# Routing scores by fp32 products on the turned residual stream, and a gated block that turns x between the halves of its projection

## The chip, the cores and the metric

The kernel runs on one core of one Trainium2 chip. The metric is the device time of one execution in microseconds (us), and the reference point is the median of three runs. One further execution was taken by the hardware profiler; all rows below come from it. Engines: PE is TensorE's matmul, PEld its weight load, DVE is VectorE, ACT is ScalarE, POOL is GpSimd, SP is SyncE, which here only issues DMAs.

## The reference

Two layers work on x of 256 tokens by 1024 columns, all in float32. Each layer has a mixer (attention, recurrence, short convolution), a channel mixer (dense in layer 0, experts in layer 1) and a gated per-layer embedding:

```python
x = x + rms_norm(y, g_mix_post[i])              # y: the mixer's output
h = rms_norm(x, g_ffn_pre[i])
# layer 1: moe_swiglu(h, ...)
logits = jnp.einsum('bsd,de->bse', h, router)   # router 1024 x 8
top_val, top_idx = lax.top_k(logits, 2)
top_w = jax.nn.softmax(top_val, axis=-1)
# 8 experts, d_ff 3584, weighted by top_w; then x = x + rms_norm(y, g_ffn_post[i])
gate = jax.nn.sigmoid(rms_norm(x, ple_g_in[i]) @ ple_w_gate[i])
e = (p[i] @ ple_w_proj[i]) * gate               # p[i]: 256 x 256
x = x + rms_norm(e, ple_g_post[i])
```

`rms_norm(x, g)` is x times a number per token (`rstd`) times a gain per column.

## The kernel before

Large products are made of three float32r products: each operand is split into a high part and the rest, and `mm3` (L1537 to L1539) adds hi·hi, hi·lo and lo·hi. Weights stream in units of 128 x 2048 (1 MB): SP loads them into a ring of six `raw` buffers, ACT writes `w_hi` (`split`, L468), DVE writes `w_lo` (L855), PE multiplies. There are two pairs of `w_hi`/`w_lo`, so each unit's split is made while PE works on the unit before it. The order of every engine is written out by hand, with semaphores between them.

Around a norm the chain is: ACT squares x (`x_square`, L477, four halves of 128 x 512), DVE adds the sums (`x_variance`, L861), POOL takes the power (`root`, L1501), DVE scales x to `xn` (`normalise`, L867), PE turns `xn` in 16 pieces of 128 x 128 (L1611), ACT and DVE write `hT_hi` (L499) and `hT_lo` (L886) in 8 tiles each, with the gain in the same instruction. x itself is written by `update` (L909) in four halves: token tile 0 or 1, columns low or high. `gain` is L903. Where PE has nothing to do, `keep_awake` (L1595) gives it bf16 products whose result is not used.

Three places matter here.

**Gated block, layer 0 and layer 1** (`ple`). PE makes the projection of p, 24 products into banks 4 to 7, in the order kx, then token tile 1 and 0; then the norm of x (`pre_norm(i, 2)`); then the product with `ple_w_gate`, four units. In layer 1 the second token tile's banks hold the expert output, so the product for tile 0 waits until all four `gain`s have read it. ACT makes its four squares before `hT_hi`. The sigmoid reads the gate's product.

**Routing** (layer 1, after the mixer). The whole norm with `hT_hi` and `hT_lo` is made. The router is split too (L833, L1229), and 24 products with `hT` as the moving operand (128 x 256) give logits as 8 rows, which are copied (L1285), turned back (L1891) and copied (L1287). Then come the top two by `max` and `max_index` (L1289 to L1296), the exponential (L838), the ranks by products with a triangle of ones (L1899 to L1903), the table (L1317, L1319), and `select` (L1337), which builds the 0/1 matrix `sel`. Meanwhile DVE multiplies `xn` by the gain row (`scale_tokens`, L1225), and ACT and DVE split it into `xn_hi` (L729) and `xn_lo` (L1344). `gather` (L1916) multiplies these with `sel`; ACT (L734) and DVE (L1350) evacuate the gathered tokens of a pair of experts in four steps j.

**Clearing.** POOL sets `yacc` to zero after the norm's roots (L1511) and `ye_hi`, `ye_lo`, `selct` once the logits are there (L1514).

`xn` is the first 2048 columns of `arena`; `ps` are the eight PSUM banks.

## Time and profile before

| | us |
|---|---|
| median of 3 runs (2050.11 to 2051.12) | 2050.9 |
| the profiled execution's own time | 2049.46 |
| its span | 2047.7 |
| outside the span in that execution | 1.76 |

| stretch of the span | us | length |
|---|---|---|
| gated block, layer 0: last product of the dense part to first product of the gate | 579.69 to 590.00 | 10.31 |
| routing: last product of mixer 1 to first product of expert 0 | 987.77 to 1018.07 | 30.30 |
| gated block, layer 1: last expert sum to first product of the gate | 2000.64 to 2015.79 | 15.15 |

PE is busy 1996.1 us, 97% of the span, DVE 1570.9, ACT 1335.2, POOL 28.9. The mean granted clock of TensorE is 0.996 of full. A timeline row gives start, duration, engine, line, operation, tiles, count, and in brackets how long the engine was idle before it and for whom.

### The profile page before, as it was taken

To read this page: it belongs to the slowest core of one execution; us is meant where nothing else is said; L and a number is where in the kernel's file an instruction comes from. 1 tells how busy PE (TensorE), PEld (TensorE's weight loads), DVE (VectorE), ACT (ScalarE), POOL (GpSimd) and SP (SyncE) were. 2 spreads that over 40 slices of the span, in tenths; PEclk is the share of its full clock that TensorE was granted. 3 is DMA by queue.
4 is the path that set the end of the run, shared out by engine and by line. 5 is a ranking of instruction groups with operands and counts; after the bars stand their busy time and mean duration, and the time that the engine had idled before them with its cause. 6 is when DMAs were issued, how large, how long until landed. Compare 5 with 4: busy or idle time off the path is not lost.

```text
span 2047.7 us, 31540 instructions
## 1 busy us (share of the span) xinstructions
PE 1996.1 (97%) x11826; PEld 1761.8 (86%) x11840; DVE 1570.9 (77%) x1680; ACT 1335.2 (65%) x1486; POOL 28.9 (1%) x41
## 2 busy tenths in 40 slices
PE   7999999999999999999899999999999999999997
PEld 7999999899979999999688888888888888888885
DVE  5658655644474667655799999999999999999995
ACT  5745444534465655454588787887778877787874
POOL 0000000000000000000100000000000000000000
PEclk9999999999999999999999999999999999999999
DMA  8545445455554545436399999999999999999990
GB/s 284 184 155 191 130 135 189 155 186 193 177 195 133 196 141 175 140 131 205 107 353 375 347 366 354 369 369 353 353 355 378 365 354 361 348 377 360 360 341 32
DMA packets 264540, 525.69 MB, mean 257 GB/s; under 512 B 9940, under 2 KB 12756, under 8 KB 264404
## 3 DMA queue, kind: packets, MB, share of 16 engines
q1 hardware_dynamic: 260948, 518.02, 72.1%
q10 hardware_dynamic: 3456, 5.80, 1.0%
q8 instruction: 92, 1.51, 0.3%
q14 instruction: 44, 0.36, 0.0%
HBM read 521.16 MB, written 1.05 MB: 255 GB/s over the span
## 4 chain that ended last, share of the span: by engine, by line
PE 92%; DVE 4%; ACT 1%; issue 1%; POOL 1%; DMA 0%; DVEq 0%; POOLq 0%; ACTq 0%; SPq 0%
PE ps L1537 28%; PE ps L1539 28%; PE ps L1538 28%; PE ps L1993 1%; DVE w_lo L855 1%; PE ps L1916 1%; PE ps L1725 1%; PE ps L1702 1%; ACT w_hi L468 1%; PE ps L1642 1%; POOL small L1501 1%; DVE hT_lo L886 0%; PE ps L1646 0%; DVE arena L867 0%; PE ps L1945 0%
## 5 line engine op out<-in xcount | busy, mean ns | idle before, releaser
L855 DVE TENSOR_TENSOR w_lo<-raw,w_hi 128x1024 fp32r<-128x1024 f32 x982 | 1177.0, 1222 | 302.2 <-ACT w_hi L468 252.2
L468 ACT ACTIVATE w_hi<-raw 128x1024 fp32r<-128x1024 f32 x982 | 1027.0, 1061 | 320.0 <-PE ps L1539 312.1
L1537 PE MATMUL ps<-hT_hi,w_hi 128*128 128x256 f32 x1632 | 466.6, 286 | 10.3 <-DVE hT_lo L886 6.2
L1539 PE MATMUL ps<-hT_hi,w_lo 128*128 128x256 f32 x1632 | 462.8, 284 | 0.0
L1538 PE MATMUL ps<-hT_lo,w_hi 128*128 128x256 f32 x1632 | 462.8, 284 | 0.0
L1537 PE MATMUL ps<-w_hi,moe 128*128 128x512 f32 x896 | 352.6, 394 | 0.0
L1539 PE MATMUL ps<-w_hi,moe 128*128 128x512 f32 x896 | 349.3, 390 | 0.0
L1538 PE MATMUL ps<-w_lo,moe 128*128 128x512 f32 x896 | 349.0, 389 | 0.0
L1537 PEld LDWEIGHTS ps<-hT_hi,w_hi 128*128 128x128 f32 x1632 | 314.2, 193 | 13.3 <-issue 7.5
L1538 PEld LDWEIGHTS ps<-hT_lo,w_hi 128*128 128x128 f32 x1632 | 314.3, 193 | 0.7 <-issue 0.5
L1539 PEld LDWEIGHTS ps<-hT_hi,w_lo 128*128 128x128 f32 x1632 | 314.1, 192 | 0.0
L1537 PE MATMUL ps<-w_hi,br_hi 128*128 128x512 f32 x616 | 241.3, 392 | 2.5 <-DVE arena L903 2.5
L1538 PE MATMUL ps<-w_lo,br_hi 128*128 128x512 f32 x616 | 240.4, 390 | 0.0
L1539 PE MATMUL ps<-w_hi,br_lo 128*128 128x512 f32 x616 | 240.2, 390 | 0.0
L1539 PEld LDWEIGHTS ps<-w_hi,moe 128*128 128x128 f32 x896 | 168.2, 188 | 35.7
L1537 PEld LDWEIGHTS ps<-w_hi,moe 128*128 128x128 f32 x896 | 168.3, 188 | 33.7
L1538 PEld LDWEIGHTS ps<-w_lo,moe 128*128 128x128 f32 x896 | 168.4, 188 | 33.4
L616 ACT ACTIVATE arena<-ps 128x1024 f32<-128x1024 f32 x34 | 51.8, 1524 | 153.1 <-PE ps L1539 153.1
L1537 PEld LDWEIGHTS ps<-w_hi,br_hi 128*128 128x128 f32 x616 | 116.0, 188 | 26.5 <-DVE arena L903 2.9
L1539 PEld LDWEIGHTS ps<-w_hi,br_lo 128*128 128x128 f32 x616 | 116.0, 188 | 24.4
L1538 PEld LDWEIGHTS ps<-w_lo,br_hi 128*128 128x128 f32 x616 | 116.1, 188 | 23.6
L1537 PE MATMUL ps<-w_hi,hT_hi 128*128 128x512 f32 x160 | 62.7, 392 | 4.4 <-DVE hT_lo L886 4.4
(251 smaller groups left out, 1656.5 us busy)
## 6 DMA issues: line engine op xcount, KB each, us to landing
raw<-in_moe_w_gate_dram SPq DMA_DIRECT2D x112, 1024.0 KB, 6.4
raw<-in_moe_w_up_dram SPq DMA_DIRECT2D x112, 1024.0 KB, 6.5
raw<-in_moe_w_down_dram SPq DMA_DIRECT2D x112, 1024.0 KB, 6.2
raw<-in_w_in_dram SPq DMA_DIRECT2D x92, 1024.0 KB, 5.1
raw<-in_w_branch_dram SPq DMA_DIRECT2D x12, 1024.0 KB, 5.1
raw<-in_dense_w_gate_dram SPq DMA_DIRECT2D x11, 1024.0 KB, 5.2
raw<-in_dense_w_up_dram SPq DMA_DIRECT2D x11, 1024.0 KB, 5.2
raw<-in_dense_w_down_dram SPq DMA_DIRECT2D x11, 1024.0 KB, 5.2
```

The source lines that it names most:

```text
L468: act.activation(w_hi[:, k % NSPL, cols], raw[:, k % RING, cols], ACT.Copy).then_inc(hi_ready, 1)
L616: act.activation(dst, src, ACT.Silu if name == "gate" else ACT.Copy).then_inc(evac_act, 1)
L855: dve.tensor_tensor(w_lo[:, k % NSPL, cols], raw[:, k % RING, cols], w_hi[:, k % NSPL, cols].bitcast(F32), ALU.subtract).then_inc(lo_ready, 1)
L1501: pool.tensor_tensor(small[:, dst:dst + 1], small[:, src:src + 1], minus_half[:, 0:1], ALU.pow)\
L1537: pe.matmul(o, l_hi, r_hi_, start=start, stop=False, skip_group_check=True)
L1538: pe.matmul(o, l_hi, r_lo_, start=False, stop=False, skip_group_check=True)
L1539: return pe.matmul(o, l_lo, r_hi_, start=False, stop=True, skip_group_check=True)
L1642: pe.matmul(ps[:, 2048 + P * j:2048 + P * j + P], hL[:, cols], h1[:, cols], start=True, stop=True, skip_group_check=True)
L1702: ins = pe.matmul(o, A[f"av{grp}"][:, 512 * t + HD * hh:512 * t + HD * hh + HD], aPT[:, 512 * q + P * j:512 * q + P * j + P], start=(j == ...
L1725: ins = pe.matmul(o, qT, kT, start=False, stop=True, skip_group_check=True)
L1916: ins = pe.matmul(o, part[:, DM * t + P * k:DM * t + P * k + P], sel[:, t, :], start=(a == 0 and t == 0 and part is xn_hi), stop=(t == NT ...
L1993: ins = pe.transpose(bank(6)[:, P * f:P * f + P], hid[:, P * f:P * f + P], ident)
```

## The change

In routing the norm, the split router and the 24 products go. PE turns x itself (not scaled) by halves of a token tile as `update` writes them (`turn`), ACT copies the low half of the turned columns to SBUF and DVE the high half (`low_half`, `high_half`), and 16 plain fp32 products with 8 moving columns, the turned x as the stationary operand, give the logits as 128 x 8 (`score`). The router times its gain stands ready in `rg` (loaded by SP's queue during mixer 1). `rstd` is applied when DVE reads the logits. `xn_hi` and `xn_lo` are made from x with `rstd` as scale, `xn_lo` after the top-two step; the gain of a column goes into the evacuation of the gather, which becomes two instructions for each j instead of one, and the first gather uses four banks instead of two. `p_split(1)` moves behind the table. POOL's clearing moves into mixer 1.

In both gated blocks PE makes the projection of token tile 1, turns x itself, and makes the projection of tile 0 while ACT and DVE write `hT`. The squares follow in the middle of the weight splits, and `rstd` is the scale of the sigmoid. `TURN`, `XN_BEFORE` and `R_DIFF` only keep the semaphore counts in step.

```diff
+        def gather_bank(j, first):
+            return bank((2, 3, 6, 5)[j] if first else 2 + j % 2).rearrange("p (k e s) -> p k e s", k=2, e=2)
+        def turned_x(t, h):
+            return bank(2 * t + h)
+        def logits(t):
+            return bank(4 + 2 * t)[:, 0:NE]
...
+                if i:
+                    sp.dma_start(rg[:, :, :], io["moe_router"][0].rearrange("(k p) e -> p k e", p=P))\
+                      .then_inc(rout_loaded, 16)
...
+            def low_half(t):
+                act.wait_ge(r_turned, 2 * t + 1)
+                act.activation(xT[:, t, 0:4, :].rearrange("p k s -> p (k s)"), turned_x(t, 0), ACT.Copy)\
+                   .then_inc(r_low, 1)
...
                 for t in range(NT):
-                    a = slice(DM * t, DM * t + DM)
-                    act.wait_ge(xn_scaled, t + 1)
-                    act.activation(xn_hi[:, a], xn[:, a], ACT.Copy).then_inc(xn_hi_ready, 1)
...
+                    act.wait_ge(rstd_ready, NT * 4 + t + 1)
+                    act.activation(xn_hi[:, DM * t:DM * t + DM], x[:, t, :], ACT.Copy, scale=small[:, 8 + t:9 + t])\
+                       .then_inc(xn_hi_ready, 1)
...
+            def route():
+                x_square(4, 0, 0)
+                low_half(0)
+                x_square(4, 0, 1)
+                x_square(4, 1, 0)
+                low_half(1)
+                x_square(4, 1, 1)
+                gain_load(1, 1)
+                split_tokens()
+                p_split(1)
+                act.wait_ge(r_step, R_DIFF)
+                act.activation(rt[:, RT_EX:RT_EX + 16], rt[:, RT_DF:RT_DF + 16], ACT.Exp).then_inc(r_exp, 1)
...
+                for a in range(2):
+                    ins = act.activation(gathered_slots(xg_hi, b, 2 * j + a), gather_bank(j, first)[:, a], ACT.Identity,
+                                         scale=token_gain(2 * j + a))
+                ins.then_inc(e_xhi, 1)
...
-                    act.activation(half(sig, t, j), y_dense(t, j), ACT.Sigmoid).then_inc(pl_sig, 1)
+                    act.wait_ge(rstd_ready, NT * n + t + 1)
+                    act.activation(half(sig, t, j), y_dense(t, j), ACT.Sigmoid, scale=small[:, 8 + t:9 + t])\
+                       .then_inc(pl_sig, 1)
...
                 for u in range(2, U_PLE):
                     split(turns, k + u)
+                    if u == 2:
+                        pre_norm(i, 2)
...
-                dve.wait_ge(rstd_ready, NT * n + 1)
-                normalise(n, 0, 0, DM)
-                x_variance(n, 1)
-                dve.wait_ge(rstd_ready, NT * n + 2)
-                normalise(n, 1, 0, 512)
-                normalise(n, 1, 512, DM)
+                if m < 2:
+                    dve.wait_ge(rstd_ready, NT * n + 1)
...
+                if i:
+                    high_half(0)
                 x_variance(n + 1, 0)
...
-                x_variance(n + 1, 0)
                 update(n, 1, 1, 4)
...
+                    if i and u == U_OUT + 1:
+                        router_weights()
...
-            def scale_tokens():
-                dve.wait_ge(hT_hi_ready, 5 * KT)
-                dve.wait_ge(gfull_loaded, 16)
-                for t in range(NT):
-                    a = xn[:, DM * t:DM * t + DM]
-                    dve.tensor_tensor(a, a, gfull, ALU.mult).then_inc(xn_scaled, 1)
...
+                dve.wait_ge(rout_loaded, 16)
+                g = prm[:, R_FFN + KT:R_FFN + 2 * KT].rearrange("p (k a) -> p k a", a=1)
+                dve.tensor_tensor(rg[:, :, :], rg[:, :, :], g.to_broadcast([P, KT, NE]), ALU.mult).then_inc(rg_ready, 1)
...
+            def high_half(t):
+                dve.wait_ge(r_turned, 2 * t + 2)
+                dve.tensor_copy(xT[:, t, 4:8, :].rearrange("p k s -> p (k s)"), turned_x(t, 1)).then_inc(r_high, 1)
...
+                x_variance(4, 1)
+                high_half(1)
                 step(dve.memset(rt[:, RT_TAB:RT_TAB + 4 * TAB], -1.0))
-                split_tokens()
-                dve.wait_ge(r_log, 1)
...
+                    dve.wait_ge(r_log, t + 1)
+                    one = dve.tensor_scalar(rt[:, RT_LG + NE * t:RT_LG + NE * t + NE], logits(t), small[:, 8 + t:9 + t],
+                                            None, ALU.mult)
...
                 assert n == R_DIFF
+                split_tokens()
...
                 dve.tensor_copy(nsw_i[:, :], rt[:, RT_PL + 1:RT_PL + 2]).then_inc(sweeps_ready, 1)
+                p_split(1)
...
+                for a in range(2):
+                    k = 2 * j + a
+                    ins = dve.scalar_tensor_tensor(out=gathered_slots(xg_lo, b, k), in0=gather_bank(j, first)[:, a],
+                                                   scalar=token_gain(k), in1=gathered_slots(xg_hi, b, k).bitcast(F32),
+                                                   op0=ALU.mult, op1=ALU.subtract)
+                ins.then_inc(e_xlo, 1)
...
+                split(0, base + 1, [0])
                 for j in range(4):
-                    gathered(0, 1, j)
+                    gathered(0, 1, j, True)
+                split(0, base + 1, [1])
...
+                    if u == 2:
+                        for t in range(NT):
+                            x_variance(n, t)
...
-                    if n == 4:
-                        pool.memset(yacc, 0.0).then_inc(e_acc, 1)
-                        pool.wait_ge(r_log, 1)
-                        for a in (ye_hi, ye_lo, selct):
-                            pool.memset(a.bitcast(F32), 0.0).then_inc(e_ylo, 1)
-                        pool.memset(comb[:, :], 0.0).then_inc(e_ylo, 1)
...
                             pool.wait_ge(at_v, NH * DEPTH)
-                            pool.memset(rout, 0.0).then_inc(rout_zeroed, 1)
+                            pool.memset(yacc, 0.0).then_inc(e_acc, 1)
+                            pool.wait_ge(mg, 4 * DEPTH)
+                            for a in (ye_hi, ye_lo, selct):
+                                pool.memset(a.bitcast(F32), 0.0).then_inc(e_ylo, 1)
+                            pool.memset(comb[:, :], 0.0).then_inc(e_ylo, 1)
...
-                    pe.wait_ge(post_gain, 4 * (n - 1) + 1)
-                    keep_awake(0, 3 if i == 0 else 6)
+                    if i == 0:
+                        pe.wait_ge(post_gain, 4 * n)
+                    else:
+                        keep_awake(0, 4)
                 for t in range(NT):
                     for k in range(KT):
...
+                        if m == 2:
+                            if k % 4 == 0:
+                                pe.wait_ge(x_ready, 4 * (n - 1) + 2 * t + k // 4 + 1)
...
+                        a = x_flat if m == 2 else xn
                         ins = pe.transpose(h_turned(m, k)[:, P * t:P * t + P],
-                                           xn[:, DM * t + P * k:DM * t + P * k + P], ident)
+                                           a[:, DM * t + P * k:DM * t + P * k + P], ident)
...
                 pe.wait_ge(p_loaded, 64 * (i + 1))
-                keep_awake(0, 9)
+                if i == 0:
+                    keep_awake(0, 9)
...
-                    ins = mm3(bank(4)[:, 0:S], r_hi[:, cols], r_lo[:, cols], hT_hi[:, k, :], hT_lo[:, k, :],
-                              start=(k == 0))
...
-                for t in range(NT):
-                    ins = pe.transpose(bank(5)[:, NE * t:NE * t + NE], logT[:, P * t:P * t + P],
-                                       cst[0:NE, C_ID:C_ID + NE])
...
+                def turn(t, h):
+                    pe.wait_ge(x_ready, 4 * 3 + 2 * t + h + 1)
+                    for k in range(4 * h, 4 * h + 4):
+                        ins = pe.transpose(turned_x(t, h)[:, P * (k % 4):P * (k % 4) + P],
+                                           x_flat[:, DM * t + P * k:DM * t + P * k + P], ident)
+                    ins.then_inc(r_turned, 1)
+                def score(t, h):
+                    if h:
+                        pe.wait_ge(r_high, t + 1)
+                    else:
+                        pe.wait_ge(r_low, t + 1)
+                    for k in range(4 * h, 4 * h + 4):
+                        ins = pe.matmul(logits(t), xT[:, t, k, :], rg[:, k, :], start=(k == 0), stop=(k == KT - 1))
+                    if h:
+                        ins.then_inc(r_log, 1)
+                keep_awake(0, 11)
+                turn(0, 0)
+                turn(0, 1)
+                pe.wait_ge(rg_ready, 1)
+                score(0, 0)
+                turn(1, 0)
+                score(0, 1)
+                turn(1, 1)
+                score(1, 0)
+                score(1, 1)
+                p_turn(1)
                 keep_awake(0, 9)
                 pe.wait_ge(r_step, R_DIFF)
...
+                    if first:
+                        pe.wait_ge(sweeps_ready, 1)
+                    else:
+                        pe.wait_ge(e_xlo, pair * 4 + (j - 1))
...
+                    if first:
+                        pe.wait_ge(p_lo, 2)
...
-                for kx in range(2):
-                    take(turns, k, kx)
-                    for t in (1, 0):
-                        if left and kx == 0 and t == 0:
-                            left()
+                def project(t):
+                    for kx in range(2):
                         for j in range(2):
                             ins = mm3(bank(4 + 2 * t + j), br_hi[:, 2, S * kx + P * t:S * kx + P * t + P],
                                       br_lo[:, 2, S * kx + P * t:S * kx + P * t + P],
                                       wh[:, kx, 512 * j:512 * j + 512], wl[:, kx, 512 * j:512 * j + 512],
                                       start=(kx == 0))
-                    ins.then_inc(part_used, 1)
+                        if t == 0:
+                            ins.then_inc(part_used, 1)
+                pe.wait_ge(p_lo, i + 1)
+                for kx in range(2):
+                    take(turns, k, kx)
+                project(1)
                 pre_norm(i, 2)
+                if i:
+                    pe.wait_ge(post_gain, 4 * 5)
+                project(0)
```

PE, gated block of layer 0, from the projection's last product to the first of the gate (`br_hi` holds the split p, `cst` the identity). Before:

```order
L1537 MATMUL ps<-w_hi,br_hi 128x512
L1538 MATMUL ps<-w_lo,br_hi 128x512
L1539 MATMUL ps<-w_hi,br_lo 128x512
L1595 MATMUL ps<-maskb,identb 128x512 x3
L1611 MATMUL ps<-cst,arena 128x128 x16
L1537 MATMUL ps<-w_hi,hT_hi 128x512
```

After:

```order
L1576 MATMUL ps<-w_hi,br_hi 128x512
L1577 MATMUL ps<-w_lo,br_hi 128x512
L1578 MATMUL ps<-w_hi,br_lo 128x512
L1656 MATMUL ps<-cst,x 128x128 x16
L1576 MATMUL ps<-w_hi,br_hi 128x512
```

Twelve of the 24 projection products now stand behind the 16 turns, which read `x`, not the scaled copy in `arena`, and the three bf16 products are gone.

PE, from the end of mixer 1 to the ranks. Before:

```order
L1595 MATMUL ps<-maskb,identb 128x512 x9
L1807 MATMUL ps<-cst,arena 128x128 x4
L1595 MATMUL ps<-maskb,identb 128x512 x8
L1611 MATMUL ps<-cst,arena 128x128 x16
L1537 MATMUL ps<-hT_hi,br_hi 128x256
L1538 MATMUL ps<-hT_lo,br_hi 128x256
L1539 MATMUL ps<-hT_hi,br_lo 128x256
```

After:

```order
L1634 MATMUL ps<-maskb,identb 128x512 x11
L1931 MATMUL ps<-cst,x 128x128 x8
L1941 MATMUL ps<-rg,arena 128x8 x4
L1931 MATMUL ps<-cst,x 128x128 x4
L1941 MATMUL ps<-rg,arena 128x8 x4
L1931 MATMUL ps<-cst,x 128x128 x4
L1941 MATMUL ps<-rg,arena 128x8 x8
L1853 MATMUL ps<-cst,arena 128x128 x4
L1634 MATMUL ps<-maskb,identb 128x512 x9
L1961 MATMUL ps<-arena,cst 128x8
```

Turns and products of 8 columns alternate, the turns of p (L1807, now L1853) stand behind the logits, and the second group of bf16 products is gone.

DVE, from the last updates of x to the top two. Before:

```order
L909 SCALAR_TENSOR_TENSOR x<-arena,small,x 128x512
L867 TENSOR_SCALAR arena<-x,small 128x1024
L861 TENSOR_SCALAR small<-small 128x1
L867 TENSOR_SCALAR arena<-x,small 128x512 x2
L1229 TENSOR_TENSOR br_lo<-arena,br_hi 128x1024
L1234 TENSOR_TENSOR br_lo<-ps,br_hi 128x512
L886 SCALAR_TENSOR_TENSOR hT_lo<-ps,prm,hT_hi 128x256 x8
L1225 TENSOR_TENSOR arena<-arena 128x1024 x2
L1282 MEMSET arena 128x72
L1344 TENSOR_TENSOR moe<-arena,moe 128x1024 x2
L1285 COPY arena<-ps 8x256
L1287 COPY arena<-ps 128x16
```

After:

```order
L1256 COPY arena<-ps 128x512
L885 TENSOR_SCALAR small<-small 128x1
L934 SCALAR_TENSOR_TENSOR x<-arena,small,x 128x512
L885 TENSOR_SCALAR small<-small 128x1
L1256 COPY arena<-ps 128x512
L1310 MEMSET arena 128x72
L1314 TENSOR_SCALAR arena<-ps,small 128x8 x2
L1322 MAX arena<-arena 128x8 x2
```

Between the last update and the logits one copy of 128 x 512 is left. The two `moe` instructions (now L1379) stand behind the top two, ahead of the first use of the exponential (L1335).

## Rows read from the trace of the kernel before

**Rows 1.** What PE waited for: us in all, times, longest

```profile
PE ps L1537 <- DVE hT_lo L886: 14.7, 6, 4.2
PE ps L1611 <- DVE arena L867: 13.8, 7, 8.8
```

**Rows 2.** Three stretches: length, busy us (count) by engine, granted clock, DMA

```profile
579.69:590.00 10.31, 7.95 (x44) 6.34 (x43) 9.07 (x18) 8.23 (x20) 2.09 (x3) 1.00 0.35 114
987.77:1018.07 30.30, 20.78 (x125) 15.37 (x127) 25.88 (x65) 15.29 (x29) 6.42 (x9) 0.89 0.21 69
2000.64:2015.79 15.15, 10.51 (x47) 7.71 (x46) 8.89 (x20) 6.76 (x22) 2.64 (x4) 0.89 0.09 35
```

**Rows 3.** Timeline, gated block of layer 0: start, us, engine, line, operation

```profile
582.50 0.74 DVE L909 SCALAR_TENSOR_TENSOR x<-arena,small,x 128x512 f32<-128x512 f32 x1
586.02 2.35 DVE L855 TENSOR_TENSOR w_lo<-raw,w_hi 128x1024 fp32r<-128x1024 f32 x2
588.29 3.22 DVE L886 SCALAR_TENSOR_TENSOR hT_lo<-ps,prm,hT_hi 128x256 fp32r<-128x256 f32 x8
```

**Rows 4.** Timeline, gated block of layer 1

```profile
2001.78 0.39 PE L1539 MATMUL ps<-w_hi,br_lo 128*128 128x512 f32 x1
2004.64 0.73 PE L1537 MATMUL ps<-w_hi,br_hi 128*128 128x512 f32 x1 [2.47 <-DVE arena L903]
2005.51 0.74 DVE L909 SCALAR_TENSOR_TENSOR x<-arena,small,x 128x512 f32<-128x512 f32 x1
2011.77 1.91 PE L1611 MATMUL ps<-cst,arena 128*128 128x128 f32 x16
2013.13 3.03 ACT L499 ACTIVATE hT_hi<-ps,prm 128x256 fp32r<-128x256 f32 x8 [6.12 <-PE ps L1611]
```

**Rows 5.** Timeline, routing

```profile
990.17 1.89 PE L1595 MATMUL ps<-maskb,identb 128*128 128x512 bf16 x8
991.08 0.74 DVE L909 SCALAR_TENSOR_TENSOR x<-arena,small,x 128x512 f32<-128x512 f32 x1
993.81 2.39 DVE L867 TENSOR_SCALAR arena<-x,small 128x512 f32<-128x512 f32 x2 [0.66 <-POOL small L1501]
1006.82 0.24 DVE L1289 MAX8 arena<-arena 128x8 f32<-128x8 f32 x2
1008.84 0.39 PE L1899 MATMUL ps<-arena,cst 128*128 128x8 f32 x2 [0.22 <-DVE arena L1296]
1009.13 0.17 DVE L1301 TENSOR_TENSOR arena<-arena 128x16 f32<-128x16 f32 x1 [0.35 <-ACT arena L838]
1009.75 0.37 PE L1903 MATMUL ps<-arena,cst 128*128 128x8 f32 x2
1010.24 0.17 DVE L1310 SCALAR_TENSOR_TENSOR arena<-ps,arena 128x16 f32<-128x16 f32 x1 [0.52 <-PE ps L1903]
1012.49 2.15 PE L1916 MATMUL ps<-hT_hi,moe 128*128 128x256 f32 x16 [0.62 <-DVE hT_hi L1337]
```

**Rows 6.** Groups by shape: busy us, mean ns of one | idle before them

```profile
L734 ACT ACTIVATE moe<-ps 128x512 fp32r<-128x512 f32 x20 | 12.0, 600 | 5.6 <-PE ps L1916 4.8 <-PE ps L1922 0.8
L1111 DVE COPY arena<-ps 128x512 f32<-128x512 f32 x8 | 5.5, 687 | 1.3 <-PE ps L1736 1.3
L1425 DVE SCALAR_TENSOR_TENSOR hT_lo<-ps,cslot,hT_hi 128x1024 fp32r<-128x1024 f32 x2 | 2.6, 1284 | 0.5 <-ACT hT_hi L775 0.5
L477 ACT ACTIVATE arena<-x 128x512 f32<-128x512 f32 x24 | 15.1, 628 | 10.3 <-DVE x L909 5.4 <-DMA x<-in_x_dram 4.3
```

**Rows 7.** The line of w_lo: ns minimum/median/maximum of all 982

```profile
L855 DVE TENSOR_TENSOR w_lo<-raw,w_hi x982: 1200/1225/1228, 12.9 to 2028.1; 128x1024 fp32r<-128x1024 f32 x197
```

**Rows 8.** Stretches around falls of the clock, columns as in rows 2

```profile
617.90:622.40 4.50, 2.19 (x16) 1.71 (x16) 2.74 (x7) 2.19 (x8) 1.50 (x2) 1.00 0.00 0
992.06:997.80 5.74, 2.18 (x16) 1.71 (x16) 4.87 (x6) 3.36 (x8) 2.48 (x3) 1.00 0.25 93
1001.10:1004.60 3.50, 3.48 (x16) 3.49 (x17) 3.46 (x5) 2.28 (x3) 0.00 (x0) 0.50 0.00 0
```

108 lines of the change are left out of this document (41 added, 67 removed).

## The prediction, made before the changed kernel was run

> **What bounds the kernel now.** I read the page's busy shares first: PE is busy 97% of the span, so only time in which PE waits or works at nothing useful can be won. The list of PE's waits comes next. It has two large lines, 14.7 us for `hT_lo` and 13.8 us for the scaled `xn` [rows 1], both in norms. Then I cut the span where PE's useful products stop and start again: 10.31 us at the gated block of layer 0, 30.30 us at routing, 15.15 us at the gated block of layer 1 [rows 2]. In all three DVE is the engine most in use after PE, and at routing (9.07, 25.88 and 8.89 us busy), and PE's own busy time includes bf16 products that only fill. The sum below is made for these three stretches. Everything else is untouched, or has cover.
>
> A wide product (128 x 512 moving) takes 0.228 us: the first six of the last gated block start at 2000.64 and the sixth at 2001.78 [rows 2, 4]. So 12 of them take 2.73 us. A turn takes about 0.11 us: 16 in 1.91 with 0.17 of pipeline end [rows 4].
>
> **Gated block, layer 0.** Now: 24 products (5.45 us), three fillers, 16 turns, then 2.3 us of waiting for `hT_lo`. After: 12 products end at 579.69 + 2.73 = 582.4. PE turns x of tile 0 (written by then), then tile 1, whose last half is written at 583.24 [rows 3], or 583.1 with the small `x_variance` gone from ahead of it. The turns end at 584.1, the other 12 products at 586.9. On DVE the pair of weight subtractions (2.35 us) [rows 3] follows `update` directly, to 585.5, then 8 tiles of `hT_lo` at 3.22/8 = 0.40 us; four of them, which is what the first gate unit waits for, are there at 587.2. `hT_hi` (3.03 us for 8 [rows 4]) starts at about 583.8 and is ahead. The gate starts at 587.2, not 590.0: **-2.8 us**. What is late next is DVE, by 0.3 us against PE; so the 1.6 us of `normalise` that go count once, and turning x early without the projection behind it would give nearly the same.
>
> **Gated block, layer 1.** Now PE makes six products, idles 2.47 us until the last `gain`, makes the 18 others from 2004.64, partly at half rate (the first takes 0.73 us), and turns from 2011.77 [rows 4]. After: 12 products to 2003.4, four fillers to 2004.2, turns of tile 0 to 2005.1, of tile 1 behind its halves. The last is written at 2006.25 [rows 4], some 0.1 earlier without the `x_variance`, so the turns end at 2006.7 and the other 12 products at 2009.4. ACT makes the first four `hT_hi` from 2006.0 to 2007.5, DVE the first four `hT_lo` by 2008.4: hidden, with 1.0 us to spare. The gate starts at 2009.4, not 2015.79: **-6.4 us**. If PE worked at half rate there, the 12 products would take 5.1 us and the gain would be 4.0.
>
> In both blocks the four squares now stand between ACT's weight splits. They take 4 x 0.63 us [rows 6] and a short read of each sum, together some 3.3 us. A unit of the gate lasts 5.45 us and its split 2.1 us on ACT and 2.35 on DVE [rows 3], so the next unit's `w_lo` is ready some 2.5 us before PE wants it. Without that cover it would cost up to 3.3 us a block.
>
> **Routing.** PE's last product of the mixer starts to leave at 987.77. Eleven fillers at 0.21 us (8 in 1.89 less the end, [rows 5]) last to 990.1. Two groups of four turns end at 991.05. A product with an 8-column operand takes (1009.75 - 1008.84)/4 = 0.23 us [rows 5]: it has the same 128 x 128 fp32 stationary and 8 moving columns as the 16 new ones, so this is a near price and not a bound; 16 take 3.6 us. ACT's copy of 128 x 512 takes 0.60 and DVE's 0.69 [rows 6]. Walking through the hand-offs (0.1 us each): the first scores run 991.5 to 992.4, turns to 992.8, scores to 993.7, turns to 994.2 (the last half of x was written at 991.82 [rows 5]; behind `high_half(0)` and a wait for ACT's second square it is written near 993.1, still in time), scores to 995.1. The last four need `high_half(1)`, which stands on DVE behind `x_variance(4, 1)` and so behind ACT's fourth square; it is done at 995.3. Scores end at 996.3, `max` starts at 996.8, where it started at 1006.82 [rows 5]. That is 10.0 us earlier: the normalisation (with an L867 pair of 2.39 us), the router's `w_lo`, 8 `hT_lo`, the gain row and `xn_lo` are all gone from ahead of it.
>
> From `max` to the ranks' first product 2.02 us pass [rows 5]: 998.85. Here the change puts back what it took away: the two `xn_lo` of 128 x 1024, 1.28 us each by the nearest row [rows 6], between 1.22 (a subtraction without scale [rows 7]) and 1.28. DVE goes on at 1001.35. From L1301 to the gather's first product it is 3.36 us, less 0.52 us of waiting for ranks [rows 5], which PE will have made long before: 2.84. The gather starts at 1004.2 instead of 1012.49. With four banks it doesn't stop between j=1 and j=2: 32 products at 0.134 us (16 in 2.15) and four turns are 4.8 us, where it took 1018.07 - 1012.49 = 5.58. Its two evacuations per j cost 0.8 us on each engine instead of 0.6 to 0.7, but PE's first unit needs only j=0 and 1, and DVE starts on them at once. Expert 0 starts at 1009.0: -9.1 us at full clock.
>
> **The clock.** From 990.1 to about 997 PE has no wide product, only turns and 8-column products. In the trace the clock fell at 997.8, when PE had done nothing but 16 turns for 5.74 us since 992.06. It stayed at 1.00 over 4.50 us with 16 turns from 617.90 [rows 8]. The new stretch of 6.9 us is longer than both, so I take it that the clock falls to 1.2 GHz near 995.8. The last scores then take up to 0.9 us more, the turns of p 0.4, and of the nine fillers that follow nearly all run at half rate (0.43 us), as full rate came back 3.5 us after work resumed at 1001.1 [rows 8]. The ranks are then done at 1003.1 and not 1000.0, and they take the place of DVE's chain (which is at the same point at 1002.8). Gather at 1005.3: routing gives **-8.0 us** instead of -9.1.
>
> The Trainium skill (TensorE: Matmul & The Clock Gate, Part 4: PE-mode transpose) says that turns don't count as activity for the clock. The stretch at 617.90 speaks against it: 16 turns and nothing else for 4.50 us, and the clock stayed at 1.00. Its rule is the third rival below.
>
> **Hidden, at nothing.** POOL's clearing, part of its 6.42 us in the routing stretch [rows 2], moves beside mixer 1's weight subtractions. L855 never took more than 1.228 us in 982 [rows 7], though POOL cleared `attT` beside it, so I take 0. The router's DMA is 32 KB on SP's queue some six units ahead of its use. The gather's evacuation in the later pairs adds 0.15 us a step to DVE, about four steps in three pairs; DVE had idle time there and PE waited for neither. Bounds together: 0 to +1.5 us.
>
> **Sum:** -2.8 - 6.4 - 8.0 = -17.2 us. Against the profiled execution's 2049.46 that is 2032.3. The median before is 1.4 us above that execution, so I forecast 2050.9 - 17.2 = **2033.7 us**.
>
> **Rivals.**
> 1. The clock holds through the scores. For it: 8-column products keep PE's instruction queue as busy as wide ones do. Against it: few columns stream. Then routing gives 9.1: 2032.6 us.
> 2. The select is late for PE: the eight fillers ahead of the gather end at about 1001.8 in rival 1 (1004.6 in the forecast), and the gather comes at 1004.2. An idle time of 2.47 us was followed by half rate [rows 4]. The gather is then 1.8 us slower: 2034.4 from rival 1, 2035.5 from the forecast.
> 3. The clock falls 2.5 us after the last filler, at 992.6, since neither turns nor 8-column products hold it up. Then 12 to 16 scores take double, `max` starts near 1000.2, the ranks end near 1005.4, the gather starts near 1007.7: routing gives 5.6, in all -14.8: 2036.1 us. The Trainium skill's rule on transposes is this one.
> 4. The squares push the weight splits: up to 3.3 us in each block come back, 2040.3 us. Against it: 2.5 us of slack per unit.
> 5. The change doesn't do what it says in layer 0: DVE sets the end there before and after (its chain from the last `update` to the fourth `hT_lo`), and if the subtractions wait for their `w_hi`, the 2.8 us go: 2036.5 us.
> 6. Slower than before. The expert loop runs `sweeps` times, once if no expert has more than 128 tokens. The logits are now rounded otherwise; a token whose second and third scores agree to that rounding goes to another expert. If that takes an expert from 128 to 129 tokens, a second sweep is added: 2000.64 - 1018.07 = 982.6 us, 3016 us. It decides at 129 tokens, where the mean is 256 x 2 / 8 = 64. The trace shows one sweep.
>
> **How the numbers follow.** Forecast 0.43, rival 1 0.25, rival 2 0.09, rival 3 0.12, rival 4 0.04, rival 5 0.03, rival 6 0.01, other losses (0.02 of them above 17 us) 0.03. The range of eight in ten takes in the forecast, rivals 1 to 3 and the +1.5 of the hidden parts, and 2 us below for hand-offs shorter than I assume: 2030.5 to 2038.5. A measurement of this kernel can tell about 0.2% (4 us) from no change: faster 0.96, same 0.01, slower 0.03.
>
> **What would show it.** In the profile after: the gate of layer 0 starts 7.5 us after the dense part's last product, that of layer 1 8.8 us after the last expert sum, expert 0 21 to 22 us after the mixer; `max` 9 to 10 us after the mixer's last product; the wait of PE for scaled `xn` has halved (three of the six norms still have it); half rate on the nine fillers. I am wrong if PE waits for `w_lo` in a gate, if the scores cost more than 0.23 us at full clock, or if the gather waits for `xn_lo`.

## The result, and the profile after

The changed kernel took 2029.72 us (median of four executions, 2029.42 to 2031.92), the kernel before 2050.77: ratio 0.990, 95% interval 0.9883 to 0.9917. The forecast was 2033.7 us, with a range from 2030.5 to 2038.5, so the time came out 0.8 us under the range. The profiled execution took 2029.66 us, 19.8 less than the one before. One execution of a kernel below (2191.6 us, mean granted clock 0.85, where all others have 0.993 or more) ran in a slow state and is left out of every figure.

First the busy time of each engine over the span (page), then what PE waited for (us in all, times, longest):

```profile
PE 1991.0 (98%) x11822; PEld 1758.5 (87%) x11835; DVE 1563.4 (77%) x1683; ACT 1336.8 (66%) x1499; POOL 27.0 (1%) x40
```

```profile
PE ps L1656 <- DVE arena L891: 11.1, 5, 8.7
PE ps L1576 <- DVE hT_lo L911: 6.2, 3, 3.5
PE ps L2059 <- DVE arena L1437: 2.3, 8, 0.3
```

The line of `hT_lo` was 14.7 and that of the scaled `xn` 13.8 [rows 1]. Of the 11.1 us that are left for `xn`, 8.7 are the kernel's first norm and belong to no part of the change. The three stretches of [rows 2], in the same view (length, busy time by engine, granted clock, DMA share):

```profile
579.09:586.42 7.33, 7.33 (x42) 6.02 (x40) 7.20 (x13) 5.83 (x13) 0.55 (x1) 1.00 0.24 84
984.30:1004.64 20.34, 18.94 (x126) 14.22 (x127) 16.62 (x54) 13.02 (x25) 2.22 (x4) 0.92 0.24 79
1987.24:1996.02 8.78, 8.46 (x45) 6.49 (x44) 7.70 (x17) 4.63 (x15) 1.10 (x2) 1.00 0.00 0
```

| stretch | before | forecast | after | won |
|---|---|---|---|---|
| gated block, layer 0 | 10.31 | 7.5 | 7.33 | 3.0 |
| routing | 30.30 | 22.3 | 20.34 | 10.0 |
| gated block, layer 1 | 15.15 | 8.8 | 8.78 | 6.4 |
| the rest of the span | | 0 | | 0.5 |

The rest is mixer 0, which ended 0.6 us earlier although nothing in it changed (below), less 0.1 elsewhere. The experts took 982.60 us, before 982.57.

Routing on PE (timeline: start, duration, engine, line, operation, count, idle time before it and for whom):

```profile
984.53 2.32 PE L1634 MATMUL ps<-maskb,identb 128*128 128x512 bf16 x10
986.69 1.04 PE L1931 MATMUL ps<-cst,x 128*128 128x128 f32 x8
988.07 1.03 PE L1941 MATMUL ps<-rg,arena 128*128 128x8 f32 x8 [0.34 <-ACT arena L739]
...
990.71 2.08 PE L1941 MATMUL ps<-rg,arena 128*128 128x8 f32 x16
992.65 0.65 PE L1853 MATMUL ps<-cst,arena 128*128 128x128 f32 x4
993.53 3.39 PE L1634 MATMUL ps<-maskb,identb 128*128 128x512 bf16 x8 [0.22 <-issue]
...
1000.38 4.07 PE L1981 MATMUL ps<-hT_hi,moe 128*128 128x256 f32 x32 [0.70 <-DVE hT_hi L1372]
1004.28 0.60 PE L1989 MATMUL ps<-cst,hT_hi 128*128 128x128 f32 x4
```

The scores stand where the forecast put them, and each fp32 product (two rows of the trace) costs 0.225 us. Half rate shows only in the fillers of 993.53. What DVE did meanwhile:

```profile
993.17 0.24 DVE L1322 MAX8 arena<-arena 128x8 f32<-128x8 f32 x2
995.12 2.48 DVE L1379 SCALAR_TENSOR_TENSOR moe<-x,small,moe 128x1024 fp32r<-128x1024 f32 x2
998.12 0.17 DVE L1344 SCALAR_TENSOR_TENSOR arena<-ps,arena 128x16 f32<-128x16 f32 x1
```

L1344 is the first to read the ranks (PE had them by 997.9), and it waited for nothing: `xn_lo` covered the slow fillers. In this execution the fall of the clock cost nothing.

### The profile page after: what moved, and what is told of

Read it like the earlier page. It is cut to its first block, busy times and chain, and to the rows that moved or that the text cites. A ratio compares the mean times of both kernels' runs of the same rounds, so it can differ in the third digit from the quotient of the medians.

```text
span 2027.9 us, 31552 instructions
## 1 busy us (share of the span) xinstructions
PE 1991.0 (98%) x11822; PEld 1758.5 (87%) x11835; DVE 1563.4 (77%) x1683; ACT 1336.8 (66%) x1499; POOL 27.0 (1%) x40
## 4 chain that ended last, share of the span: by engine, by line
PE 94%; DVE 2%; ACT 1%; issue 1%; POOL 1%; DMA 0%; DVEq 0%; POOLq 0%; SPq 0%; ACTq 0%
PE ps L1576 29%; PE ps L1578 29%; PE ps L1577 29%; PE ps L2059 1%; PE ps L1981 1%; PE ps L1770 1%; PE ps L1747 1%; ACT w_hi L479 1%; PE ps L1687 1%; DVE w_lo L879 1%; PE ps L1691 0%; PE ps L1656 0%; POOL small L1543 0%; PE ps L2013 0%; PE ps L2012 0%
```

## The experiments

All times are medians of the executions compared; "stretch" is the length of one of the three in the profiled execution of that kernel. The kernels of this section ran in four groups, each on one chip with the kernel before beside it. Its medians in them lie between 2050.35 and 2051.24 us, so a difference of times across groups is uncertain by up to 0.9 us. The changed kernel ran three times, so that its scatter is part of the result. In the diffs `-` and `+` are against the kernel named.

**The changed kernel, second and third time.**

> The changed kernel once more, unchanged. Theory: 2029.4 to 2029.8 us in most executions, ratio 0.9897; its profiled execution within 0.3 us of the median, the forecast's offset of 1.4 us between profiled execution and median was one execution's luck. The start of mixer 0 comes out 0.0 to 0.6 us away from the first profile of this kernel. Rival: the medians differ by 1.4 us from the profiled execution again, then the profiler takes something away.

> The changed kernel a third time, to see one more case. Theory: the routing stretch is between 20.3 and 24.3 us by where half rate falls; median 2030 to 2032, and the difference of the profiled execution to 2027.9 us of span is the half rate at the start plus that in routing. Rival: a stretch of 20.3 us and yet a time over 2031.

Measured: 2033.03 us (2030.15 to 2034.60), then 2030.29 (2029.85 to 2031.59). Together the twelve executions lie between 2029.4 and 2034.6, median 2030.3. The profiled executions differ in routing. Stretch, then the time at half rate, of the second:

```profile
984.72:1008.96 24.24, 23.54 (x125) 17.90 (x127) 16.63 (x54) 13.03 (x25) 2.22 (x4) 0.72 0.19 66
992.50:1006.20 13.70, 13.48 (x49) 9.32 (x50) 9.03 (x36) 5.41 (x8) 0.00 (x0) 0.50 0.04 13
```

and of the third:

```profile
984.86:1006.51 21.65, 20.68 (x127) 15.94 (x127) 16.63 (x54) 13.01 (x25) 2.22 (x4) 0.84 0.22 74
991.30:998.30 7.00, 7.00 (x30) 5.05 (x29) 4.50 (x20) 4.87 (x8) 0.55 (x1) 0.51 0.24 77
```

DVE has the same work in all three (16.62 or 16.63 us), PE is slower. Where the 3.9 us of the second went stands in its rows of DVE (timeline) and PE:

```profile
994.09 0.24 DVE L1322 MAX8 arena<-arena 128x8 f32<-128x8 f32 x2
1000.56 0.17 DVE L1344 SCALAR_TENSOR_TENSOR arena<-ps,arena 128x16 f32<-128x16 f32 x1 [1.54 <-PE ps L1965]
```

```profile
1003.31 5.46 PE L1981 MATMUL ps<-hT_hi,moe 128*128 128x256 f32 x32
```

The last scores cost 0.5 us more, the ranks 1.5 (now DVE waits for them), the fillers behind them 0.5, the gather 1.4. In the third only the scores are hit: `max` comes 10.1 us after the mixer instead of 8.9. The same code stands in four other kernels below, with stretches of 21.65 to 21.72. So 21.7 is the common case, 20.34 and 24.24 are one each of seven profiles, and the first profile was the lucky one. Profiled executions were not always near their median (2034.06 against 2033.03, 2031.59 against 2030.29).

**The gated blocks alone**, on the kernel before (`ple`, its squares, DVE's and POOL's part; routing untouched).

```diff
...
+                project(1)
                 pre_norm(i, 2)
+                if i:
+                    pe.wait_ge(post_gain, 4 * 5)
+                project(0)
```

> The kernel before with the two gated blocks changed and routing left alone. Theory (the three stretches are independent and the gain is their sum, 3.0 + 9.9 + 6.4): -9.4 us, about 2041.4 us, stretches 7.3 and 8.8 us long as in the changed kernel, routing 30.3. Rival (part of what routing seemed to give came from the earlier start that layer 0 gives, or the gated blocks interact with routing through the DMA ring): under -8 or over -11 us. If the drift of 0.6 us in mixer 0 belongs to the changed gated block it shows here too, with -10.0.

**Routing alone**: the changed kernel with the gated blocks as before.

```diff
...
-                project(1)
                 pre_norm(i, 2)
-                if i:
-                    pe.wait_ge(post_gain, 4 * 5)
-                project(0)
...
```

> The changed kernel with the two gated blocks as before. Theory: routing alone gives -9.9 us, about 2040.9 us, stretch of routing 20.3 us, gated blocks 10.3 and 15.2. Rival (the clock's fall costs what I charged for it, 1.1 us, and the other microsecond is drift): -8 to -9 us. Between the logits and the ranks DVE's xn_lo of 2.5 us is what the gather waits for, so the fall of the clock shows in PE's rows but not in the stretch.

Measured: the gated blocks alone 2041.23 us, ratio 0.9956 (0.9942 to 0.9970), stretches 7.33 and 8.78, as forecast; routing alone 2042.14 us, ratio 0.9959 (0.9945 to 0.9972), routing 21.65 where its theory had 20.3. That is -9.4 and -8.5 against 2050.59, together -17.8, where both together gave 20.5 (2030.3 against 2050.8, the middle of the medians of before). Each difference of medians is uncertain by about a microsecond, so the missing 2.7 us are not all shown. Both profiles have a piece of it outside the three stretches. In the profile of routing alone the wait ahead of the gate of layer 0, which that kernel still has, was followed by half rate (0.43 us a product):

```profile
589.13 0.50 PE L1572 MATMUL ps<-w_hi,hT_hi 128*128 128x512 f32 x1 [2.31 <-DVE hT_lo L909]
...
591.13 0.63 PE L1574 MATMUL ps<-w_hi,hT_lo 128*128 128x512 f32 x1
591.55 0.63 PE L1572 MATMUL ps<-w_hi,hT_hi 128*128 128x512 f32 x1
```

It is no part of the stretch and cost 1.7 us more. In the profile of the gated blocks alone PE waited for `w_lo` inside mixer 1, a wait that neither the profile before nor the first one after has there, and half rate followed:

```profile
757.89 0.36 PE L1542 MATMUL ps<-hT_hi,w_hi 128*128 128x256 f32 x1 [1.78 <-DVE w_lo L857]
```

```profile
759.20:762.70 3.50, 3.50 (x19) 3.50 (x19) 3.50 (x7) 2.71 (x4) 0.00 (x0) 0.51 0.77 257
```

From the gate of layer 0 to the end of mixer 1 this execution took 400.06 us, where before it was 397.77 and in the changed kernel 397.88. It was 1.6 us above its median, though, so this piece may be missing in the other four. In the profile of routing alone, on the other hand, the 18 products of layer 1's gated block ran at full clock:

```profile
1993.47:2007.04 13.57, 8.93 (x46) 6.56 (x46) 8.88 (x20) 6.76 (x22) 2.64 (x4) 1.00 0.11 39
```

The same code took 15.15 in [rows 2]. So 1.6 of the 6.4 us that the change won there is half rate that this code has in some executions only: in two of the three profiles with the old gated block of layer 1.

**POOL's clearing moved alone**, on the kernel before.

```diff
                     if n == 4:
-                        pool.memset(yacc, 0.0).then_inc(e_acc, 1)
...
                             pool.memset(rout, 0.0).then_inc(rout_zeroed, 1)
+                            pool.memset(yacc, 0.0).then_inc(e_acc, 1)
```

> The kernel before with one edit: POOL clears the expert accumulator during mixer 1 and not during the norm of routing. Theory (POOL and DVE get in each other's way: the two scalings of 128 x 512 took 2.39 us beside POOL's clearing of 1.8 us, 0.88 in the other norms): the pair takes 0.9 us and the kernel gains 1.5 us. Rival (the pair was long for another reason, such as the weight DMA or the ACT reads): no change, pair still over 2 us. If so, the clearing moved into mixer 1 in the changed kernel is free as I said.

Measured: 2049.45 us, ratio 0.9997 (0.9988 to 1.0006), too little for the times to tell. The trace tells it:

```profile
995.42 0.88 DVE L867 TENSOR_SCALAR arena<-x,small 128x512 f32<-128x512 f32 x2 [0.67 <-POOL small L1501]
```

```profile
989.38:1018.07 28.69, 20.66 (x125) 15.25 (x127) 24.28 (x65) 15.28 (x29) 4.66 (x8) 0.94 0.23 72
```

The pair took 0.88 us instead of 2.39, and the stretch is 1.6 shorter. POOL's clearing had held DVE's scaling up by 1.5 us. In the kernel before it ran from 993.72 to 995.53, and the first scaling, started at 993.81, took 2.00 us where the median of this line is 0.49:

```profile
993.72 1.81 POOL L1511 MEMSET arena<- 128x2048 f32 x1
```

Moved into mixer 1 it costs nothing that shows: the 1.81 us clearing meets one short subtraction of DVE there (0.42 us, as without it), and the shorter clearings (0.54 to 0.96 us) meet three of the weight subtractions. None of these 982 took longer than 1.233 us.

```profile
L879 DVE TENSOR_TENSOR w_lo<-raw,w_hi x982: 1205/1225/1233, 12.8 to 2008.2; 128x1024 fp32r<-128x1024 f32 x197
```

The Trainium skill (SBUF — State Buffer, Who interferes with whom) has both halves: a `tensor_scalar` of VectorE can take the port pair it shares with GpSimd, so one of the two blocks, while an instruction with two SBUF inputs only collides with a GpSimd instruction that reads. By that, 2.39 against 0.88 for the scalings and 1.22 as ever for the subtractions beside a clearing, which only writes, is what one would see; the trace agrees.

**Both halves of the projection ahead of the turns**, on the changed kernel.

```diff
                 project(1)
-                pre_norm(i, 2)
                 if i:
                     pe.wait_ge(post_gain, 4 * 5)
                 project(0)
+                pre_norm(i, 2)
```

> The changed kernel with both halves of the projection ahead of the turns in the two gated blocks, so x is turned unscaled but nothing of the projection stands behind the turns. By my sentence on layer 0 (turning x early without the projection behind it gives nearly the same, DVE being the bound): 0 to 0.5 us lost in layer 0. Theory after reading the profile of the changed kernel: DVE and PE are close to each other only while 12 products stand behind the turns; without them the turns end at the projection's end + 1.9 us and the fourth hT_lo comes some 2 us after that: layer 0 loses 2.0 us, layer 1 1.5 us, about +3.5 us on 2029.4 to 2034.6.

Measured: 2038.06 us (2037.68 to 2039.93), ratio 0.9935 (0.9921 to 0.9949).

```profile
579.58:588.98 9.40, 7.37 (x42) 6.13 (x40) 7.29 (x13) 5.17 (x12) 0.55 (x1) 1.00 0.41 145
1991.18:2002.95 11.77, 8.49 (x44) 6.37 (x44) 7.00 (x15) 3.92 (x14) 1.10 (x2) 1.00 0.00 0
```

```profile
588.98 0.50 PE L1576 MATMUL ps<-w_hi,hT_hi 128*128 128x512 f32 x1 [2.03 <-DVE hT_lo L911]
```

Layer 0 loses 2.1 us and layer 1 3.0, twice what I expected there (PE also waited 1.10 us for tile 0's banks). Another 1.7 are half rate behind the gate of layer 1. So the 12 products behind the turns are worth at least 5 us, the larger part of what the two blocks won. Without this cover the rest of the change (the unscaled x and the squares' new place) still gives 0.9 us in layer 0 (10.31 to 9.40) and 1.8 in layer 1 (13.57 at full clock to 11.77).

**The squares ahead of `hT_hi` again**, on the changed kernel.

```diff
-                    if u == 2:
-                        pre_norm(i, 2)
...
+            pre_norm(0, 2)
             split(0, U_MIX + U_DENSE + LEAD)
...
+            pre_norm(1, 2)
```

> The changed kernel with the four squares of the gated blocks put back ahead of ACT's hT_hi, out of the weight splits. It asks what the squares' place is worth. Theory: in layer 0 the squares (4 x 0.63 us and reads) fit before the turns end but for the last, so hT_hi starts 0.5 us late and the gate starts 0.0 to 0.5 us late; in layer 1 ACT has 1.0 us to spare and the same holds: 0 to +1.0 us in all. Rival (the squares between the weight splits cost something, as my fourth rival had it): faster than the changed kernel by up to 1 us.

Measured: 2033.35 us (2032.99 to 2033.59), ratio 0.9912 (0.9898 to 0.9925); layer 0 took 9.17, layer 1 8.80. DVE in this kernel, then DVE in the changed one:

```profile
584.59 2.36 DVE L879 TENSOR_TENSOR w_lo<-raw,w_hi 128x1024 fp32r<-128x1024 f32 x2 [1.74 <-ACT w_hi L479]
```

```profile
582.44 2.35 DVE L879 TENSOR_TENSOR w_lo<-raw,w_hi 128x1024 fp32r<-128x1024 f32 x2
```

The squares hold back ACT's split of the gate's first unit, DVE waits for it, and `hT_lo` comes behind. Their new place is worth 1.8 us in layer 0, nothing in layer 1. My fourth rival had the sign wrong.

**Where routing's time goes.** Five edits of the changed kernel.

Two wide products behind each of the first two groups of scores:

```diff
                 score(0, 0)
+                keep_awake(5, 2)
                 turn(1, 0)
                 score(0, 1)
+                keep_awake(5, 2)
```

> The changed kernel with four wide bf16 products put between the turns and the scores of routing, two behind the first scores and two behind the second. They cost 4 x 0.213 = 0.85 us of PE at full clock. Theory (the scatter of the changed kernel, 2029.4 to 2034.6, is the clock's fall in routing, which costs 0 to 4 us by where it falls): the clock holds through routing or falls later and shorter; the stretch is 21.2 us in every execution, the highest time comes under 2032.5 and the median near 2030.5. Rival (the scatter comes from elsewhere, the start of the kernel above all, or narrow products hold the clock as little with as without these four): scatter as before and the median 0.85 us higher, about 2031.9.

Measured: 2030.92 us, ratio 0.9902 (0.9887 to 0.9918), executions from 2030.2 to 2034.5. The stretch was 21.05 and half rate began right behind the scores, at 994.0. The scatter stayed, as the rival had it, but at a median a microsecond under its 2031.9: unclear, and no help.

One wide product ahead of every score product:

```diff
+                        keep_awake(5, 1)
                         ins = pe.matmul(logits(t), xT[:, t, k, :], rg[:, k, :], start=(k == 0), stop=(k == KT - 1))
```

> The changed kernel with one wide bf16 product ahead of each of the 16 score products. They cost 16 x 0.213 = 3.4 us of PE at full clock. Theory (it is the want of wide work during turns and scores that lets the clock fall, and that fall makes the scatter): full clock through the whole stretch of routing, 23.7 us long, executions at 2032.8 to 2034.4 with only the start's 1 to 1.5 us of scatter left. Rival (the clock falls there whatever PE does, or the scatter is from elsewhere): half rate in this stretch too, 25 us or longer, and executions 5 us apart.

Measured: 2033.15 us (2032.77 to 2033.91), ratio 0.9915 (0.9902 to 0.9929). The stretch up to the gather, and its rest:

```profile
985.00:1003.09 18.09, 15.54 (x107) 11.17 (x107) 12.73 (x46) 10.50 (x19) 2.22 (x4) 1.00 0.27 88
1003.09:1008.49 5.40, 5.40 (x33) 5.40 (x34) 3.75 (x8) 2.52 (x6) 0.00 (x0) 0.68 0.00 0
```

```profile
989.34 0.28 PE L1942 MATMUL ps<-rg,arena 128*128 128x8 f32 x2
989.48 0.38 PE L1634 MATMUL ps<-maskb,identb 128*128 128x512 bf16 x1
989.69 0.28 PE L1942 MATMUL ps<-rg,arena 128*128 128x8 f32 x2
```

The clock held through turns, scores and ranks, as the theory said, and the executions lie within 1.1 us. It fell in the gather, where the theory had full clock: the gather now comes behind an idle time of 2.21 us and took 1.5 us more. Filler and product together take 0.35 us (989.34 to 989.69), not 0.225 + 0.213: a score product beside a wide one costs 0.14. The stretch of 23.84 is near the 23.7 forecast only because the 1.4 us saved in the scores came back in the gather.

`xn_lo` of tile 0 between the two logit reads:

```diff
                         one.then_inc(r_step, 1)
+                        split_tokens([0])
...
-                split_tokens()
+                split_tokens([1])
```

> The changed kernel with the rest of token tile 0 (xn_lo, 1.24 us) made by DVE between the reads of the two logit blocks, where it idled 0.88 us. Theory A (DVE's chain from the logits to the select sets the time of the gather at full clock): -0.9 us, gather 0.9 us earlier, if the ranks come in time. Theory B (the clock's fall delays PE's fillers and the ranks behind them, which xn_lo has covered so far): the ranks become what DVE waits for and only 0.2 us or nothing is left.

Measured: 2030.63 us (2028.74 to 2033.78), ratio 0.9894 (0.9879 to 0.9909); stretch 21.65, and DVE now waits for the ranks:

```profile
1002.21 0.17 DVE L1345 SCALAR_TENSOR_TENSOR arena<-ps,arena 128x16 f32<-128x16 f32 x1 [1.11 <-PE ps L1966]
```

Theory B in this execution. It took 2033.78 us, the most of the four; 2.6 of these are in mixer 1, where PE waited 2.22 us for `w_lo` at 757.96 and half rate followed. The fastest execution, 0.7 us under the changed kernel's fastest, would fit A where the clock falls late, but has no profile: this is not shown.

No fillers ahead of the ranks:

```diff
                 p_turn(1)
-                keep_awake(0, 9)
```

> The changed kernel without the nine fillers ahead of the ranks' products. Theory: the ranks are earlier (1.5 us where the fillers ran at half rate), which frees nothing as xn_lo is what the select waits for; but the clock comes back later, since only the eight fillers behind the ranks are wide: gather at half rate for part or all of its 4.07 us, +0.7 to +2.7 us where that is so, median 2031 to 2033. Rival (the fillers ahead of the ranks do nothing for the clock): the same as the changed kernel, 2030 to 2031.

Measured: 2030.38 us, ratio 0.9901 (0.9886 to 0.9916), stretch 21.60. The gather ran partly at half rate (4.67 us), as expected, yet the time is the rival's: the nine fillers are worth nothing that can be measured.

The first turns in the middle of the fillers:

```diff
-                keep_awake(0, 11)
+                keep_awake(0, 4)
                 turn(0, 0)
+                keep_awake(4, 6)
                 turn(0, 1)
```

> The changed kernel with routing's first turns (tile 0, low half, written 1.4 us before PE turns it now) moved into the middle of the fillers ahead of them, ten fillers in all instead of eleven. Theory (PE's chain of turns and scores sets the time of the logits, and it starts with a copy by ACT that could run during the fillers): the scores end 0.7 us earlier, -0.7 us. Rival (update of the last half of x, by DVE behind ACT's squares, sets the end): 0 to -0.2 us.

Measured: 2029.87 us (2028.71 to 2031.06), ratio 0.9896 (0.9880 to 0.9911), stretch 19.75. `max` came 8.28 us after the mixer instead of 8.87: 0.6 of the 0.7.

The last three together, with five fillers ahead of the ranks:

```diff
                 p_turn(1)
-                keep_awake(0, 9)
+                keep_awake(0, 5)
```

> The changed kernel with three edits in routing: the first turns in the middle of the fillers, xn_lo of tile 0 between the two logit reads, and five fillers ahead of the ranks instead of nine. Theory: at full clock the first gives -0.6 us (stretch 19.75 in its profile against 20.34) and the second -0.9; the third costs nothing and makes the ranks come in time at half rate. Stretch 18.9 to 19.2 us where the clock falls late, median 1.3 us under the changed kernel's, about 2029.6. Rival (with fewer wide products the clock stays low for longer and the gather runs at half rate, 5.4 us instead of 4.07): no gain, or up to 1.3 us lost.

Measured: 2029.24 us (2028.63 to 2029.39), ratio 0.9891 (0.9876 to 0.9906), stretch 19.32, of which 0.5 us is half rate in the gather: 1.1 us under the changed kernel's 2030.3. All four executions lie under the fastest of its twelve (2029.42).

**The kernel's start.**

```diff
                   .then_inc(prm_turned, 1)
+                for _ in range(5):
+                    pe.matmul(bank(1)[:, 0:S], ident, xn[:, 0:S], start=True, stop=True, skip_group_check=True)
```

> The changed kernel with five fp32 products of 256 columns, whose result is not used, in the 3.5 us in which PE idles ahead of the kernel's first weight product. In the profiles so far the first products run at half rate (0.21 us for 256 columns instead of 0.113) for 2.5 to 5.8 us from about 16.1 us on, which costs 1.3 to 2.9 us and differs between executions. Theory (that start is where the 0.6 us of drift between the two first profiles come from, and part of the scatter): the first weight product still starts at 16.1, at full rate, the mixer of layer 0 ends 1.3 to 2.9 us earlier, the median falls by about 2 us from the changed kernel's 2031.0. Rival (the clock is then merely lower elsewhere, or fp32 fillers don't raise it): no change, or a later start by what the fillers take.

Measured: 2029.54 us (2029.45 to 2029.74), ratio 0.9894 (0.9879 to 0.9909). The kernel's first weight products, in the changed kernel and in this one:

```profile
16.46 0.41 PE L1577 MATMUL ps<-hT_lo,w_hi 128*128 128x256 f32 x1
16.68 0.41 PE L1578 MATMUL ps<-hT_hi,w_lo 128*128 128x256 f32 x1
```

```profile
16.54 0.28 PE L1577 MATMUL ps<-hT_lo,w_hi 128*128 128x256 f32 x1
16.66 0.28 PE L1578 MATMUL ps<-hT_hi,w_lo 128*128 128x256 f32 x1
```

They start 0.22 and 0.12 us apart. The first of all started at 16.35 instead of 16.11, and mixer 0 ended at 381.7 instead of 383.3. The granted clock in the view by stretches says 1.00 at the start for both, so there the durations must be read instead. In the other profiles half rate at the start ended between 19.0 and 22.1 us. The profile before had it to 21.6 and the first one after to 20.3: 1.3 us at half rate less, which is the 0.6 us of mixer 0. Routing's stretch was 21.66, as in the third profile of the changed kernel, and the execution took 2029.47 us where that one took 2031.59: 2.1 less. Against the median of the twelve it is 0.8, so the start's gain is shown by the trace rather than by the times; the scatter fell from 5.2 to 0.3 us over four executions, which routing's draw may share in.

The four last edits together:

> The three edits in routing and the five products at the start together. Theory: the gains add, 2031.0 - 2.0 - 1.3 = 2027.7 us, and the executions scatter less than the changed kernel's 2029.4 to 2034.6, since the start no longer does. Rival: the scatter is that of routing alone and stays, 2026 to 2031.

Measured: 2026.97 us (2026.60 to 2028.91), ratio 0.9884 (0.9869 to 0.9899), 3.3 us under the changed kernel and the fastest here; stretch 19.48. The theory's 2027.7 was 0.7 too high. By their medians the two parts had given only 1.1 and 0.8, and the 1.4 us between their sum and 3.3 are not explained. The executions lie 2.3 us apart, so the scatter did not go.

## Why the prediction was right or wrong

**Gated block, layer 0: right.** -3.0 for -2.8, the gate 7.33 us after the dense part for 7.5. The sentence that turning x early without the projection behind it would give nearly the same is wrong: it gives 2.1 us less. I had counted DVE's chain as bound on its own; but `hT_lo` also waits for the turns, and these move 2.7 us back when all 24 products stand ahead of them.

**Gated block, layer 1: right,** 8.78 for 8.8. What I left out is that the 15.15 before held 1.6 us of half rate that isn't there in every execution.

**The hidden parts: right.** The squares, the clearing and the gather's second evacuation cost nothing: in the first profile PE's only waits for `w_lo` are two of 1.0 us in the mixers, as before, and the experts took 982.60 us for 982.57. I didn't see that the squares' old place and the clearing's old place cost 1.8 and 1.5 us; both were inside stretches whose length I worked out anew, so no term was wrong for it.

**Routing: the step that failed.** -10.0 in the first profile for -8.0. It has three parts. At full clock the sum was 21.2 and came out 20.34: `max` 8.87 us after the mixer for 9.03, 7.21 from there to the gather for 7.4, and 4.26 from the gather to expert 0 for 4.8. The last is the one real mis-sizing: I took 2.15/16 = 0.134 us a product, but that row holds one pipeline end, and the price is 0.122 (32 in 3.90). The clock's fall was priced at 1.1 as if it were one number. Seven profiles of the same code show 0, 1.3 (five times) and 3.9. Its time was forecast as 5.7 us after the last filler; measured were 4.1 to 6.4 us after the first turn. Its mechanism, late scores and then ranks that take the place of DVE's chain, is what two of the five common cases show (DVE waits 0.55 and 0.59 us for them) and the costliest (1.54 us); in the other three only the scores are late. But what the first profile drew was the end at which it costs nothing.

**The offset: wrong.** I carried 1.4 us from the profiled execution to the median, as if it belonged to the kernel. The changed kernel's first profile lay at its median. This is 1.3 us of the miss.

**The miss, added up** against 2029.72: routing 2.0, the start 0.6, layer 0 0.2, the offset 1.3, less 0.1, which is 4.0. Against the twelve executions' 2030.3 it is 3.4, still 0.2 us under the range, whose lower side allowed only for shorter hand-offs and not for a draw of the clock in the kernel's favour.

**Readings and signs.** That DVE is the engine most in use after PE holds for the last stretch only; in the other two it is busier than PE (9.07 against 7.95, 25.88 against 20.78 [rows 2]). No term hangs on it. Two signs missed on the early side, `max` at 8.87 us for 9 to 10 and expert 0 at 20.34 for 21 to 22, and the wait for scaled `xn` went from 13.8 to 11.1 us: it halved only if the first norm's 8.7 is left aside.

**The rivals.** The first (clock holds) gave 2032.6, and the first profile looks like it in time, but not by its mechanism: the clock did fall. The second did not occur: the gather ran at full clock in six of the seven profiles, and in the seventh it had no idle time ahead of it. What it describes was seen in another kernel, the one with a wide product ahead of each score product: 2.21 us idle, then half rate and 1.5 us more. The third (the fall comes 2.5 us after the last filler) did not occur either, the earliest fall was at 4.1. As falls came 4.1 to 6.4 us after the first turn, the 4.50 us at full clock from 617.90 say less against it than I took them to. With turns and narrow products alone the clock fell in all seven profiles, and with a wide product ahead of each narrow one it held for 18.1 us; what turns alone do is not separated by any run. The fourth had its sign wrong, the fifth is refuted by 7.33, the sixth by one sweep.

**Left open:** the 2.7 us by which the two parts alone fall short of both together, of which half rate outside the stretches explains 1.7 in each of two profiles, while what the executions without a profile had is not known; why PE waits 1.3 to 2.2 us for `w_lo` at 756 to 762 us in seven of the seventeen profiles and not in the others; and why the clock came back 3.0 us after wide work resumed in one execution and 11 us in another.

## What to carry to other kernels

Where PE goes without wide products for some microseconds, the price of the clock is a spread (here 0 to 3.9 us), not a number: profile the same kernel two or three times before a stretch's length is used as a term, and let the range reach to both ends. A chain that ends in two engines is priced by moving each alone; the cover (12 products behind the turns) was worth 5 us where the shorter chain seemed to do the work. And instructions that take over twice as long as their like (2.39 us for 0.88) are a reason to look at what another engine does at that time.

## What was unexpected of the hardware

- Half rate at the kernel's start lasted to 19.0 to 22.1 us by execution. The granted clock reads 1.00 there in nine of fifteen profiles and 0.50 in six. Five fp32 products in the idle time ahead removed it, in both kernels that had them. The Trainium skill (TensorE: Matmul & The Clock Gate, Part 1: The HAM clock gate) says that the number of products at the lower clock differs between executions of one kernel; the trace agrees.
- An fp32 product with 8 moving columns costs 0.225 us alone and 0.14 behind a wide product: so its columns are not what bounds it alone. Its weight loads (the row below: 0.19 us each, two a product) may be; no run separates them.
- A clearing by POOL (1.81 us) stretched DVE's scalings from 0.88 to 2.39 us; subtractions with two SBUF inputs, beside shorter clearings, took 1.22 us as ever.

```profile
L1941 PEld LDWEIGHTS ps<-rg,arena x32: 186/192/192, 988.0 to 992.5; 128*128 128x128 f32 x32
```
